# Values in residue order, chunk fronts beside the keys, levels beside attention, and a recurrence of the states

### What is the reference?

```python
M = jnp.where(strict, jnp.einsum('bhncd,bhnjd->bhncj', kb, kc) * decay, 0.0)
A = jnp.eye(C, dtype=jnp.float32) + M
rhs = jnp.concatenate([vb, kb * jnp.exp(gc)[..., None]], axis=-1)
uw = lax.linalg.triangular_solve(A, rhs, left_side=True, lower=True, unit_diagonal=True)
u, w = uw[..., :dv], uw[..., dv:]
...
def step(state, inp):
    u_i, w_i, qk_i, qd_i, kd_i, gl_i = inp
    v_new = u_i - jnp.einsum('bhcd,bhde->bhce', w_i, state)
    o_i = (jnp.einsum('bhcd,bhde->bhce', qd_i, state)
           + jnp.einsum('bhcj,bhje->bhce', qk_i, v_new))
    state = state * gl_i[..., None, None] + jnp.einsum('bhcd,bhce->bhde', kd_i, v_new)
    return state, o_i
```

### What does the change do?

Six things change together.

- Values: the 17 blocks of token positions are read by stride from the input (every fourth token), so that the value products come out in residue order; the way over HBM is gone, and the norms of the tokens are reordered instead (4 KB).
- Keys: group 1 keeps 642 tokens instead of 768, group 0 keeps 258 instead of 384. The scores of the unit with the two halo tokens get small extra pieces.
- Fronts: decay, gram matrix and the transpose of v of two chunks follow each of the first four key jobs. The transposes of k move to the state chain.
- Solves: both run on VectorE ahead of the reading of the values, that is, beside the value products.
- Levels: the inverses of the two 64x64 halves are kept and merged apart, with products on 64 rows and 64 columns of the array, and the third level only computes its one 64x64 corner block. All 24 steps stand between the pieces of attention.
- States: instead of per-chunk products and a chain of states, a recurrence (K S, then T times the rest, then K times the new values, in two pairs of heads), with the steps of own products put in after each of its stages as FILL lists them. Four weight buffers, and eight more on the space of the attention keys and values from job 30 on.

```diff
--- before.py
+++ after.py
...
-KEY0 = {2: 0, 1: 256, 0: 640}
+KEY0 = {2: 0, 1: FIRST - 512, 0: FIRST - 128}
...
+V_N = {2: 8, 1: 6, 0: 3}
+V_AT = {2: 0, 1: V_N[2], 0: V_N[2] + V_N[1]}
...
-R_RAW, R_HI = 5, 4
+J_T = J_P - 5
+J_X = J_Z
+R_RAW, R_MORE, R_HI = 4, 8, 4
+R_ALL = R_RAW + R_MORE
+FILL = ((8,), (8,), (0, 9, 8), (6, 6, 5), (6, 8, 3), (6, 6, 5), (6, 6, 5), (6, 6, 5), (6, 6, 5), (6, 11, 0))
...
+            if J_X <= j < J_X + R_MORE:
+                sp.wait_ge(s_pv, UNITS)
+            sp.dma_start(w_raw[raw_slot(j)][:, 0:n], wt_d[j, :, 0:n]).then_inc(s_raw[raw_slot(j)], 16)
...
-        v2 = V[:, V_AT[2]:V_AT[2] + KLEN[2] // P, :]
-        sp.wait_ge(s_ev, J_AV + 2)
-        sp.dma_start(v2_d.rearrange("(b p) c -> p b c", p=P), v2).then_inc(s_v2w, 16)
-        sp.wait_ge(s_v2w, 16)
-        sp.dma_start(v2.rearrange("p (r b) c -> p r b c", b=2),
-                     v2_d.rearrange("(b p r) c -> p r b c", p=P, r=RES)).then_inc(s_v2r, 16)
...
+        blocks_out(0)
+        blocks_in(0)
+        load(J_AV + 3)
+        load(J_AV + 4)
+        blocks_out(1)
+        load(J_AV + 5)
+        load(J_AQ)
+        inverse_out(0)
+        blocks_in(1)
+        for j in range(J_AQ + 1, J_AQ + R_RAW):
             load(j)
+        inverse_out(1)
+        inverse_in(0)
+        inverse_in(1)
+        sp.wait_ge(s_job, J_AQ)
+        for u in range(UNITS):
+            sp.dma_start(amask[:, u, :], amask_d[:, u, :]).then_inc(s_mask[u], 16)
...
+        def level_mask(hf, l, cl):
+            e = e_no(hf, l, cl)
+            if e >= NLS:
+                pool.wait_ge(s_xp, e - NLS + 1)
+            for r in (slice(0, HB), slice(HB, P)):
+                ins = nc.gpsimd.tensor_tensor(NL[r, e % NLS], N[hf][r, cl, :, r],
+                                              bc(lmask[l][r, r].unsqueeze(1), [HB, NH, HB]), ALU.mult)
+            ins.then_inc(s_nl, 1)
...
+            c = 2 * (j - J_AK)
+            if c < NC:
+                if c == 0:
+                    dve.wait_ge(s_gw, 3)
+                front(c)
+                front(c + 1)
+                v_scaled(c)
+                v_scaled(c + 1)
...
+        solve(0)
+        dve.wait_ge(s_rs, 96)
+        solve(1)
+        for j in range(J_AV, J_AQ, 2):
+            v_read(j)
...
+        def update(first, last):
+            for e in range(first, last):
+                hf, l, cl = halves_at(e)
+                c = hf * HC + cl
+                y1, y2 = heads(y_room(e)[:, 0:NH * HB], HB), heads(y_room(e)[:, NH * HB:2 * NH * HB], HB)
+                dve.wait_ge(s_yp, e + 1)
+                if l == 0:
+                    nc.vector.tensor_tensor(TT[hf][:, cl], TT[hf][:, cl], y1, ALU.add).then_inc(s_tt, 1)
+                elif l == 1:
+                    for r in (slice(0, HB), slice(HB, P)):
+                        ins = nc.vector.tensor_tensor(TI[r, c, :, r], TT[hf][r, cl], y1[r], ALU.add)
+                    ins.then_inc(s_tt, 1)
+                else:
+                    nc.vector.tensor_copy(TI[0:HB, c, :, HB:P], y1[0:HB]).then_inc(s_tt, 1)
+                if l < LEVELS - 1:
+                    nc.vector.tensor_tensor(T[hf][:, cl], T[hf][:, cl], y2, ALU.add).then_inc(s_t, 1)
...
+        def rest(c):
+            for a in range(2):
+                dve.wait_ge(s_ks, step_no(c - 1, a))
+                if c >= 3:
+                    dve.wait_ge(s_tr, step_no(c - 2, a))
+                for h in (2 * a, 2 * a + 1):
+                    ins = nc.vector.scalar_tensor_tensor(rr[:, c % 2, h, :], chain_room(a, 0)[:, h % 2, :],
+                                                         nwrs[:, c, h:h + 1], vT[:, h, token(c)], ALU.mult, ALU.add)
+                ins.then_inc(s_r, 1)
+        def state(c):
+            for a in range(2):
+                dve.wait_ge(s_kv, step_no(c, a))
+                if c == 0:
+                    if a == 0:
+                        dve.wait_ge(s_pv, UNITS)
+                    ins = nc.vector.tensor_copy(St[:, 1, pair_of(a), :], chain_room(a, 0))
+                else:
+                    dve.wait_ge(s_s, step_no(c - 1, a))
+                    for h in (2 * a, 2 * a + 1):
+                        ins = nc.vector.scalar_tensor_tensor(St[:, (c + 1) % 3, h, :], St[:, c % 3, h, :],
+                                                             egl[:, c, h:h + 1], chain_room(a, 0)[:, h % 2, :],
+                                                             ALU.mult, ALU.add)
+                ins.then_inc(s_s, 1)
...
+        def decay_and_gram(c):
+            pe.wait_ge(s_gls, c + 1)
...
+            mm(decay_room(c), U, gls[:, c % 2].rearrange("p h c -> p (h c)"), start=True, stop=True).then_inc(s_gd, 1)
+            if c >= 2:
+                pe.wait_ge(s_n, c - 1)
+            for h in range(NH):
+                ins = mm(heads(kk_room(c))[:, h, :], kT[:, h, token(c)], kT[:, h, token(c)], start=True, stop=True)
+            ins.then_inc(s_kk, 1)
+        def v_transposed(c):
+            pe.wait_ge(s_dex, c + 1)
+            for h in range(NH):
+                ins = nc.tensor.transpose(heads(decay_room(c))[:, h, :], vT[:, h, token(c)], ident)
+            ins.then_inc(s_vt, 1)
...
+            c = 2 * (j - J_AK)
+            if 0 <= c < NC:
+                decay_and_gram(c)
+                decay_and_gram(c + 1)
+                v_transposed(c)
+                v_transposed(c + 1)
...
+        def v_tokens(gi, b):
+            if gi == 2:
+                return every_fourth(b // 2 + RES * P * (b % 2), P)
+            if gi == 1 and b >= 2:
+                return every_fourth(S - RES * P + b - 2, P)
+            first = KEY0[gi] + (0, HALO, HALO + P)[b]
+            return slice(first, first + P)
...
+        def fill(n):
+            for i in range(filled[0], filled[0] + n):
+                if i % KT == 0:
+                    own_start(i // KT)
+                own_step(i // KT, i % KT)
...
+            filled[0] += n
...
+        def level_x(e):
+            hf, l, cl = halves_at(e)
+            c = hf * HC + cl
+            if l < LEVELS - 1:
+                pe.wait_ge(s_nl, e + 1)
+            if l:
+                pe.wait_ge(s_tt, e - 2 * HC + 1)
+            elif cl == 0:
+                pe.wait_ge(s_tld, 2 * 16 * NBLK * (hf + 1))
+            if e:
+                pe.wait_ge(s_xe, e)
+            else:
+                pe.wait_ge(s_ev, J_AQ + 3)
+            if e == 2 * HC * (LEVELS - 1):
+                pe.wait_ge(s_tiz, 1)
+            room = heads(x_room(), HB)
+            for h in range(NH):
+                if l == LEVELS - 1:
+                    ins = mm(room[0:HB, h, :], N[hf][HB:P, cl, h, 0:HB], TI[HB:P, c, h, HB:P], start=True, stop=True)
+                else:
+                    for r in (slice(0, HB), slice(HB, P)):
+                        ins = mm(room[r, h, :], NL[r, e % NLS, h, :], TT[hf][r, cl, h, :], start=True, stop=True)
+            ins.then_inc(s_xp, 1)
+        def level_y(e):
+            hf, l, cl = halves_at(e)
+            pe.wait_ge(s_xe, e + 1)
+            if l:
+                pe.wait_ge(s_t, e_no(hf, l - 1, cl) + 1)
+            if e >= 2:
+                pe.wait_ge(s_tt, e - 1)
+                pe.wait_ge(s_t, min(e - 1, 4 * HC))
+            elif e == 0:
+                pe.wait_ge(s_ev, J_AQ + 4)
+            y1, y2 = heads(y_room(e)[:, 0:NH * HB], HB), heads(y_room(e)[:, NH * HB:2 * NH * HB], HB)
+            both = (slice(0, HB), slice(HB, P))
+            for h in range(NH):
+                for r in both[:2 if l < LEVELS - 1 else 1]:
+                    ins = mm(y1[r, h, :], T[hf][r, cl, h, :], X[r, hf, cl, h, :], start=True, stop=True)
+            if l < LEVELS - 1:
+                for h in range(NH):
+                    for r in both:
+                        ins = mm(y2[r, h, :], X[r, hf, cl, h, :], T[hf][r, cl, h, :], start=True, stop=True)
+            ins.then_inc(s_yp, 1)
+        def levels(first, last):
+            for e in range(first, last):
+                if e + 1 < STEPS:
+                    level_x(e + 1)
+                level_y(e)
...
+        level_x(0)
         scores(0)
+        levels(0, 3)
+        probsT(0)
         scores(1)
...
+        levels(3, 6)
+        times_v(0)
...
+        def k_state(c):
+            for a in range(2):
+                pe.wait_ge(s_s, step_no(c - 1, a))
+                for h in (2 * a, 2 * a + 1):
+                    ins = mm(chain_room(a, 0)[:, h % 2, :], kT[:, h, token(c)], St[:, c % 3, h, :], start=True, stop=True)
+                ins.then_inc(s_ks, 1)
+        def t_rest(c):
+            for a in range(2):
+                if c:
+                    pe.wait_ge(s_r, step_no(c - 1, a))
+                else:
+                    pe.wait_ge(s_tt, STEPS)
+                    pe.wait_ge(s_dte, 2)
+                    pe.wait_ge(s_egr, 2)
+                for h in (2 * a, 2 * a + 1):
+                    ins = mm(chain_room(a, 1)[:, h % 2, :], TI[:, c, h, :], rr[:, c % 2, h, :] if c else vT[:, h, token(c)],
```

(192 more changed lines are left out.)

982 lines of the change are left out of this document (384 added, 598 removed).

### Where does the old version spend its time?

The page is one execution under the profiler, slowest core; times in us unless marked ns, Lnnn a source line. Parts: engine busy times, 40 slices in busy tenths (PEclk is TensorE's granted clock), DMA queues, the critical chain, the costliest instruction groups (busy, mean ns, idle before and its releaser), DMA issues.

```text
span 680.7 us, 11014 instructions; the slowest of 8 cores (664.0 to 680.7 us)
## 1 busy us (share of the span) xinstructions
PE 596.5 (88%) x3968; PEld 535.9 (79%) x3968; DVE 288.0 (42%) x549; ACT 210.1 (31%) x379; POOL 125.1 (18%) x80
## 2 busy tenths in 40 slices
PE   1879999999999967988898779999888899999784
PEld 1665888888899965876897679899877899999562
DVE  3933464541201124324644374435254145544744
ACT  4902545221101002115338212321420133333653
POOL 1230212271412100005001435050000000000441
PEclk9899799999999978768998779999999979999899
DMA  8820020122212591000793401000028959989881
GB/s 226 273 63 0 32 63 31 63 57 67 68 58 81 174 284 35 0 1 2 191 279 79 124 21 12 1 2 1 1 69 239 276 185 289 292 271 302 262 291 72
DMA packets 39556, 82.31 MB, mean 121 GB/s; under 512 B 15824, under 2 KB 20304, under 8 KB 39504
## 3 DMA queue, kind: packets, MB, share of 16 engines
q1 hardware_dynamic: 39504, 81.61, 40.5%
HBM read 78.45 MB, written 3.15 MB: 120 GB/s over the span
## 4 chain that ended last, share of the span: by engine, by line
PE 74%; DVE 7%; DMA 7%; issue 4%; ACT 4%; SPq 2%; POOL 1%; DVEq 0%; POOLq 0%; ACTq 0%
PE A L1224 20%; PE A L1229 6%; PE A L1230 6%; PE A L1231 6%; DMA w_raw<-wt 5%; PE B L1393 4%; PE B L1537 3%; PE A L1526 3%; PE B L1544 2%; PE A L1315 2%; DMA xraw<-xT 2%; PE A L1317 2%; PE A L1316 2%; PE B L1693 1%; PE B L1253 1%
## 5 line engine op out<-in xcount | busy, mean ns | idle before, releaser
L326 POOL TENSOR_TENSOR w_lo<-w_raw,w_hi 128x1024 fp32r<-128x1024 f32 x27 | 66.4, 2461 | 330.6 <-ACT w_hi L559 330.6
L1229 PE MATMUL A<-xh,w_hi 128*128 128x512 f32 (+1 forms) x208 | 82.0, 394 | 17.4 <-POOL w_lo L326 14.6
L1224 PE MATMUL A<-hn,w_raw 128*128 128x130 f32 x704 | 82.0, 280 | 4.5 <-DVE hn L1176 3.0
L1224 PEld LDWEIGHTS A<-hn,w_raw 128*128 128x128 f32 x704 | 81.7, 196 | 4.9 <-issue 4.9
L1230 PE MATMUL A<-xl,w_hi 128*128 128x512 f32 (+1 forms) x208 | 80.8, 388 | 0.0
L1231 PE MATMUL A<-xh,w_lo 128*128 128x512 f32 (+1 forms) x208 | 80.6, 387 | 0.0
L1224 PE MATMUL A<-xow,w_raw 128*128 128x130 f32 (+1 forms) x480 | 58.8, 286 | 11.3 <-DMA w_raw<-wt 7.0
L1224 PEld LDWEIGHTS A<-xow,w_raw 128*128 128x128 f32 x480 | 57.9, 200 | 12.4 <-issue 12.2
L559 ACT ACTIVATE w_hi<-w_raw 128x1024 fp32r<-128x1024 f32 x42 | 44.0, 1054 | 70.5 <-PE A L1231 32.8
L1229 PEld LDWEIGHTS A<-xh,w_hi 128*128 128x128 f32 x208 | 40.6, 195 | 25.4 <-issue 18.0
L873 DVE SCALAR_TENSOR_TENSOR cs<-pr,prm,cs 128x1024 f32<-128x1024 f32 x24 | 35.7, 1490 | 28.7 <-ACT cs L602 27.1
(11 more groups left out here) (268 smaller groups left out, 1066.5 us busy)
## 6 DMA issues: line engine op xcount, KB each, us to landing
w_raw<-wt SPq DMA_DIRECT2D x124, 512.0 KB, 5.7
xraw<-xT SPq DMA_DIRECT2D x8, 512.0 KB, 12.2
w_raw<-wt SPq DMA_DIRECT2D x8, 384.0 KB, 4.3
amask_s<-amask SPq DMA_DIRECT2D x5, 352.0 KB, 6.4
v_d<-V SPq DMA_DIRECT2D x1, 1024.0 KB, 8.7
V<-v_d SPq DMA_DIRECT2D x1, 1024.0 KB, 6.6
v_d<-V SPq DMA_DIRECT2D x1, 768.0 KB, 5.2
xres<-xo SPq DMA_DIRECT2D x1, 520.0 KB, 6.0
```

Source lines behind the costliest of these rows:

```text
L326: ops.tensor_tensor(w_lo[:, n, :], w_raw[:, j % R_RAW, :], w_hi[:, n, :].bitcast(F32), ALU.subtract).then_inc(s_lod if on_dve(j) else s_lo ...
L1224: return mm(out, w_raw[:, j % R_RAW, k * P:(k + 1) * P], x, start=first, stop=last)
L1229: mm(out, wh, high, start=first, stop=False)
```

### What were the times without the change?

| | before |
|---|---|
| time, median of three runs | 712.55 us (698.08, 712.55, 715.13) |
| profiled execution, span of its slowest core | 680.7 us (cores 664.0 to 680.7) |
| TensorE products busy | 596.5 us, 88% |
| TensorE weight loads busy | 535.9 us, 79% |
| VectorE, ScalarE, GpSimd busy | 288.0, 210.1, 125.1 us |
| mean granted TensorE clock of that core | 0.938 of full speed |
| read from HBM | 78.45 MB, 120 GB/s over the span |

### What was predicted before the run?

TensorE was taken to bound the stretch, with other engines' latencies exposed between its blocks. The terms -14 - 20 - 12 + 6 - 8 = -48 us gave about 664 us, range 636 to 697.

### What happened to the run time?

The edit saved 4.4% of the run time.

The changed kernel took 667.5 us (median of four runs, 664.37 to 675.69) against 712.08 us of the kernel before beside it (698.08 to 715.13): a ratio of 0.956, 95% interval 0.950 to 0.961. The ratio counts only runs in which neither die of the chip ran at a lower clock than the other, so it stands for some 31 us (0.044 of 698.08 us) and not for the 44.6 us between the medians. The profiled execution of the kernel before spans only 680.7 us, and its timed runs of 711 us and more have no trace. On another chip, where the same two kernels stood side by side once more, the ratio was 0.987 (0.979 to 0.994), from 668.6 to 674.6 us against 679 to 682 us. The profiled executions themselves differ by 13.9 us (median of the cores).

The account below looks back on a forecast made before the run.

Parts of the forecast that it names:

- The solve, 14 us off the path: Second block solve, alone on the chain from 389.35 to 403.55 us: moved beside the value products, 14 us leave the path.
- The products and states, 20 us saved with waits covered by own products: Chunk products and serial state tail, 42 us: a recurrence of 176 records takes 20 us, own products covering waits; 20 us saved.
- The fronts and keys, 12 us: Chunk fronts move beside the keys at full clock, losing key transposes; with narrower keys and no waits, 12 us saved.
- A small record at 0.07 us: Level products on 64x64 tiles: half-width loads and streams bring a record to about 0.07 us if two tiles partly overlap.
- the levels 6 us dearer: Levels as 896 small records take 63 us, 6 more than the 57 us of 512 records before.
- 8 us back from attention's gaps: Levels fill attention's gaps, where TensorE was busy 12.49 of 15 us at clock 0.58, and keep 2.4 GHz: 8 us back.
- The weight wait ahead of attention stays: Ahead of attention: TensorE's wait for weights was said to stay, with no gain or cost in the sum.

### Why the prediction came out near, and where its steps failed

The forecast was 664 us, in a range of 636 to 697, and 667.5 us were measured. The total is close, but the sum behind it is not. The forecast counted 48 us of gain; in the traces it is 14 to 16 us, since two costs of 52 us together had no term, while attention with the levels gave 18.6 us in place of 2. That the total came near is luck: the sum started from a timed median of 712.55 us, 32 us above the traced execution of the same kernel.

**The main cause.** The stretch from the first scores to the last sums of the delta branch shrank from 245.6 to 167.0 us, because four stages in a row became two: the fronts left for the keys, the solve for the values, and the levels went into attention's waits. The levels are the largest single part that a run confirms: put behind attention, they cost 32 us, and their stage is 44.6 us long. Against the kernel before, where attention and levels stood one behind the other, the two together save 18.6 us (105.6 to 87.0 us). The solve that stood alone gives 15 us, the fronts some 33 us, products and states 11 us. Of the 78.6 us, the trace shows 67.7 us handed back ahead of that stretch: 15.7 us of fronts beside the keys, 32.5 us in the value products, 19.5 us in a longer weight wait. Some 6 us more come from the feed-forward part, where TensorE's waits for the low halves of split weights, 3.6 to 7.9 us on the eight cores before, are gone on all of them after; no run tests why. What is left of the difference between the traces is 13.9 us by the median of the cores, and 15 to 25 us between cores at nearly the same clock (673.9 to 680.7 us at 0.933 to 0.939 before, 655.9 to 659.4 us at 0.933 to 0.936 after).

The measured times hold more, since the kernel before was timed at 698 to 715 us there, and at 679 to 682 us on another chip, where the gain was 1.3% (0.6 to 2.1%). On that other chip, runs of the kernel before whose slowest core had a clock of 0.89 to 0.91 took 695 to 700 us, and on the chip of the kernels with adjacent values, early query weights, tiles one after the other and own products ahead, runs of the kernel before at 0.86 to 0.87 took 705 to 714 us. So a lower clock would explain the rest. That is argued, as no run of the kernel before near 712 us has a trace.

**The solve, 14 us off the path: right.** It held a stretch of 15.0 us on the chain before, beside which only 64 records of the levels (7 us) ran. In the changed kernel, put back behind the values, it cost 6.5 us by the time and 7.3 us by the stage, since the wait ahead of attention took in the other half.

**The products and states, 20 us saved with waits covered by own products: mis-sized.** All but the own products in that part took about 56 us before (98 us, less 52 of levels, and 10 for the own decays and k times q) and take 45 us after (81 us less 20 jobs of 1.79 us), so 11 us. The forecast took 42 us for the part before, because it counted all 512 records of the levels in the 99 us, and 64 of them had run beside the solve. It priced 20 us after, for 176 records. Without the 10 us for own decays and k times q it is 35 us: those 20 us, 3 us of 28 records that transpose k, 4.1 us of waits on core 1, and an estimated 9 us because the 81.0 us ran at a clock of 0.89. The covering matters little: with all own products ahead of the recurrence, the stage took 84.8 us against 80.9. The bare recurrence shows some 11 us of handovers in seven chunks, but its stage ran at clock 0.96 against 0.89.

**The fronts and keys, 12 us: right in its way, small in size.** Some 33 us left the middle (79.5 us on core 7, less 20 own jobs of 1.79 us and 11 us for own decays and the norms of q), waits and a clock of 0.91 included, and 15.7 us came to the keys: 17 us. No run tests this move alone.

**A small record at 0.07 us, so the levels 6 us dearer, and 8 us back from attention's gaps: wrong in the size that mattered.** The record takes 0.029 us. The 896 records come to 27 us, not to 63, against 57 us of the 512 full ones. With the two tiles one after the other it is 0.036 us, so the small size gives most of it and the tiles' overlap a fifth. The Trainium skill, "TensorE: Matmul & The Clock Gate", says under LDWEIGHTS that a load of weights takes as long as it has columns, and under The mechanism, in its part on packing small matmuls, that tiles at different positions overlap. The trace agrees with the second, by 0.036 against 0.029 us. With half the columns a record takes a third of the time, 0.036 us against 0.11, so it falls by more than the first rule alone gives, and the measurement decides. Attention with the levels takes 87.0 us, where attention (53.6 us) and levels (52 us) had taken 105.6: 18.6 us saved, not 2. The stretch in which the forecast read the gaps, 300 to 315 us, is in part the fronts, which begin at 309 us; over the whole of attention (53.3 us on core 7) TensorE was busy 44.6 us, at a clock of 0.75, and with the levels within it runs at 0.92.

**"The weight wait ahead of attention stays": wrong, by 19.5 us.** On the eight cores it was 2 to 5 us before and 21 to 26 us after, and the stage grew from 18.2 to 37.7 us. One DMA queue had to wait for the zeroing of the level tiles, which itself waited for the last value product (30.7 us on GpSimd), then issue 32 transfers of 16 KB at about 0.5 us each, then the masks, and then the weights that TensorE wanted. With those two weights in buffers of their own, the stage fell from 37.7 to 13.7 us. The forecast let the wait stand as it was and gave no reason.

**No term for the values: the largest miss, 32.5 us.** The forecast gave the values, which are now read in residue order, neither a cost nor a gain. The 12 strided blocks take the stationary operand at a step of four f32 elements, 16 bytes, and a record then follows after 0.233 us instead of 0.118 us. With adjacent tokens the stage was 50.3 us again, with the solves and small transfers still beside it (the output of attention is then not the reference's, so this prices the stride and repairs nothing). The Trainium skill, "SBUF — State Buffer", under Door 1, says that SBUF is read in lines of 16 bytes, that each access on a new line pays, and that four f32 elements are how far one can stride for free. At a step of four, each element lies on a line of its own. The trace agrees as to the penalty, 0.233 against 0.118 us a record, and not with a free step of four, and the measurement decides.

The same 48 us of gain from the traced 680.7 us would have been 633 us, where the profiled cores stand at 656 to 674 us. The forecast was near because it started from 712.55 us.

### What carries over to other kernels?

Price each access pattern that a change alters, and not only each product that it adds: the same 408 records took 50.4 or 82.9 us by the step of the stationary operand alone. Where two stages are woven into each other, ask what each has given up for the room: here attention lost its second space for scores, and the levels cost nothing more because they filled the waits that this left open. Walk one queue's issues in order, and ask what the first blocked one holds up behind it. And when a profiled span and the timed runs of a kernel differ by 30 us, forecast the difference of the traces and the scatter of the times apart.

### What did the runs show of the hardware that was not expected?

A 64x64 f32 record follows the one before after 0.029 us with two tiles by turns and 0.036 us without, a quarter to a third of the 0.11 us of a 128x128 record.

A step of four f32 elements in the stationary operand doubled the time from record to record, from 0.118 to 0.233 us, at a granted clock of 1.00 throughout.

The first part of the feed-forward work has the same 704 records in all kernels. On one chip, that of the kernels with adjacent values, with early query weights, with the tiles one after the other and with all own products ahead, most cores ran it at a clock near 0.81. By stretch, core 1 of the changed kernel on the chip of the first measurement, then core 1 of the one with adjacent values (the whole part, and a stretch within it); the columns are the stretch, busy time of TensorE's products, its weight loads, VectorE, ScalarE and GpSimd, the granted clock, the DMA share and GB/s:

```profile
530.70:611.40 80.70, 80.69 (x705) 80.58 (x705) 42.24 (x134) 30.01 (x86) 0.00 (x0) 0.98 0.97 315
```

```profile
505.80:601.90 96.10, 96.06 (x704) 96.09 (x705) 42.64 (x135) 30.14 (x86) 0.00 (x0) 0.79 0.85 271
...
551.00:566.00 15.00, 15.00 (x114) 15.00 (x114) 6.80 (x22) 4.79 (x15) 0.00 (x0) 0.81 0.82 247
```

That costs 15 us for the same products. The shortest record is 307 ns there, 272 ns elsewhere, and five stretches of 15 to 21 us in a row read 0.81, so here the value between 0.50 and 1.00 is no mix of 1.2 and 2.4 GHz but lies between them throughout. The Trainium skill, "TensorE: Matmul & The Clock Gate", under Seeing it yourself, tells of a limiter of peak current that takes a die to 13/16 of the clock, 0.8125; the rows agree with that figure. No run here shows what sets it off: all eight cores of the changed kernel, in the first measurement, ran the middle 60 us of the same part at 0.97 to 1.00.
